# Forgetting attention: a loop over pairs of heads replaced by one unrolled sequence of 64 steps

**Trace summary.** The page is one execution under the profiler, slowest core; times in us unless marked ns, Lnnn a source line. Parts: engine busy times, 40 slices in busy tenths (PEclk is TensorE's granted clock), DMA queues, the critical chain, the costliest instruction groups (busy, mean ns, idle before and its releaser), DMA issues. The chain is left out here.

```text
span 4107.9 us, 48749 instructions
## 1 busy us (share of the span) xinstructions
PE 3841.0 (94%) x18759; PEld 3124.4 (76%) x18759; DVE 2171.4 (53%) x2860; ACT 1506.5 (37%) x2382; POOL 412.6 (10%) x354
## 2 busy tenths in 40 slices
PE   7999888889999999999988889999999999977999
PEld 5788655667788878887778867888888887866887
DVE  4998444556543454445844555344344644355653
ACT  4564444444332332222622223223343323244322
POOL 2672122210000000001221200000000000000000
PEclk9999899999999999999998989999999999988999
DMA  5334532323333333333300023333222333400332
GB/s 170 86 123 131 166 100 94 105 74 91 89 90 96 97 93 98 95 99 88 105 14 0 0 77 102 95 95 94 92 82 78 97 98 88 137 18 10 93 97 87
DMA packets 588884, 364.06 MB, mean 89 GB/s; under 512 B 16647, under 2 KB 570455, under 8 KB 588199
## 3 DMA queue, kind: packets, MB, share of 16 engines
q1 hardware_dynamic: 583136, 349.67, 28.6%
q10 hardware_dynamic: 5575, 11.97, 0.8%
HBM read 345.70 MB, written 15.89 MB: 88 GB/s over the span
## 5 line engine op out<-in xcount | busy, mean ns | idle before, releaser
L1144 PE MATMUL later_bank<-arena 128*128 128x512 f32 (+1 forms) x6792 | 1449.4, 375 | 31.8 <-DVE arena L1117 27.2
L1144 PEld LDWEIGHTS later_bank<-arena 128*128 128x128 f32 x6792 | 1204.9, 190 | 271.8 <-DVE arena L1117 40.3
L1144 PE MATMUL middle_bank<-arena 128*128 128x512 f32 x4944 | 1141.8, 392 | 24.9 <-DVE arena L2596 9.9
L1109 ACT ACTIVATE arena<-arena 128x1024 fp32r<-128x1024 f32 (+2 forms) x526 | 545.2, 1037 | 1594.1 <-PE later_bank L1144 769.8
L1144 PEld LDWEIGHTS middle_bank<-arena 128*128 128x128 f32 x4944 | 927.2, 188 | 241.3 <-DVE arena L1117 26.6
L1117 DVE TENSOR_TENSOR arena<-arena 128x1024 fp32r<-128x1024 f32 (+2 forms) x526 | 639.5, 1216 | 568.9 <-ACT arena L1109 568.0
L1144 PE MATMUL front_bank<-arena 128*128 128x512 f32 (+3 forms) x1776 | 353.5, 360 | 14.0 <-DVE arena L1117 10.4
L1144 PEld LDWEIGHTS front_bank<-arena 128*128 128x128 f32 (+1 forms) x1776 | 295.9, 190 | 67.2 <-DVE arena L1117 12.9
L1292 POOL TENSOR_TENSOR arena<-arena 128x512 f32<-128x512 f32 x120 | 178.1, 1484 | 154.3 <-ACT arena L1497 137.6
L1626 DVE SCALAR_TENSOR_TENSOR arena<-arena,columns 128x512 f32<-128x512 f32 x120 | 131.6, 1152 | 4.3 <-DVE arena L1569 0.8
L1603 DVE SCALAR_TENSOR_TENSOR arena<-front_bank,columns,arena 128x510 f32<-128x510 f32 (+1 forms) x224 | 126.4, 625 | 4.0 <-ACT arena L1433 3.2
(11 more groups left out here) (486 smaller groups left out, 3741.5 us busy)
## 6 DMA issues: line engine op xcount, KB each, us to landing
arena<-in_w_in SPq DMA_DIRECT2D x90, 512.0 KB, 3.8
arena<-in_ffn_w_gate SPq DMA_DIRECT2D x76, 512.0 KB, 3.7
arena<-in_ffn_w_up SPq DMA_DIRECT2D x76, 512.0 KB, 3.7
arena<-in_w_mlp SPq DMA_DIRECT2D x64, 512.0 KB, 3.9
arena<-in_w_ada SPq DMA_DIRECT2D x48, 512.0 KB, 5.3
arena<-in_ffn_w_down SPq DMA_DIRECT2D x48, 512.0 KB, 3.7
ssd_cum_rows<-scratch_cum SPq DMA_DIRECT2D x64, 256.0 KB, 6.0
arena<-in_gm_w_in SPq DMA_DIRECT2D x32, 512.0 KB, 3.8
```

The lines of the kernel that those rows point to most:

```text
L1109: act.activation(self.high[q % self.AHEAD][:, 0:kb * cols], self.raw[g % RING][:, 0:kb * cols], ACT.Copy).then_inc(self.high_done, 1)
L1144: ins = pe.matmul(out, still, moving, start=first and n_pass == 0, stop=last and n_pass == 2)
```

**Timings so far.**

| what | before |
| --- | --- |
| median of 3 runs | 4117.29 us (4116.6 to 4123.46) |
| the profiled execution | 4109.66 us |
| its span in the profile | 4107.9 us |
| TensorE busy (matmul) | 3841.0 us (94%) |
| VectorE busy | 2171.4 us (53%) |
| ScalarE busy | 1506.5 us (37%) |
| GpSimd busy | 412.6 us (10%) |

**Task.**

```python
def forgetting_attention_mixer(h, w_qkvf, b_f, w_o):
    ...
    log_f = jax.nn.log_sigmoid((f_logit + b_f).astype(jnp.float32))
    cum = jnp.cumsum(log_f, axis=1).transpose(0, 2, 1)
    scale = HEAD_DIM_3 ** -0.5
    neg = jnp.finfo(jnp.float32).min
    outs = []
    for blk in range(seq // Q_BLOCK):
        q0 = blk * Q_BLOCK
        q1 = q0 + Q_BLOCK
        qb = q[:, q0:q1]
        kb = k[:, :q1]
        vb = v[:, :q1]
        logits = jnp.einsum("bqhd,bkhd->bhqk", qb, kb,
                            preferred_element_type=jnp.float32) * scale
        logits = logits + cum[:, :, q0:q1, None] - cum[:, :, None, :q1]
        mask = jnp.arange(q0, q1)[:, None] >= jnp.arange(q1)[None, :]
        logits = jnp.where(mask, logits, neg)
        p = jax.nn.softmax(logits, axis=-1)
        outs.append(jnp.einsum("bhqk,bkhd->bqhd", p.astype(vb.dtype), vb))
    o = jnp.concatenate(outs, axis=1).reshape(bsz, seq, D_MODEL)
    return o @ w_o
```

**Change tried.** The 64 steps (8 pairs of 8) are written out one after another, and step m has one place in every engine's sequence, with the scores 2 steps ahead and the turning 3 steps behind, across the borders of the pairs. The halves now alternate. The scores read the 64 rows of q and k that belong to the half, and a second product, of the identity with the mask, is accumulated onto the last 128 columns. VectorE adds the decays, takes the maximum and inverts each step's sum; GpSimd multiplies the probabilities by the inverse before they are turned. The product with v has v as its stationary operand and gives the output by features in one of two banks, from which ScalarE writes the high part and VectorE the low part of each pair. There are 6 buffers of probabilities instead of 4; the staged q, the copy of the output and its transposes are gone. In the diff, the declarations of semaphores and two counts of constants (5 becomes 4) are left out.

```diff
--- before.py
+++ after.py
@@ -2164,7 +2164,7 @@
 class Fox:
 
 
-    NJ = 2 * CH
+    NJ, BUFS, SCORES_AHEAD, TURN_AFTER = 2 * CH, 6, 2, 3
 
     def __init__(self, rg, cum_dram):
         self.rg, self.cum_dram, ins = rg, cum_dram, rg.core.ins
@@ -2176,24 +2176,23 @@
         self.v = arena.f(FIRST_AT + 2 * DB, DB).rearrange("p (c b) t -> p c (b t)", c=CH)
         self.cum_k = arena.f(SECOND_AT, FH)
         spare = FIRST_AT + 3 * DB
-        self.s = [arena.f(spare + n, 1)[:, 0, :] for n in range(4)]
-        self.p_t = [arena.f(spare + 4 + n, 1)[:, 0, :] for n in range(2)]
-        self.q_b = arena.f(spare + 6, 2)
+        self.s = [arena.f(spare + n, 1)[:, 0, :] for n in range(self.BUFS)]
+        self.p_t = [arena.f(spare + self.BUFS + n, 1)[:, 0, :] for n in range(2)]
         self.f_raw, self.f_abs, self.cum, self.ones = (arena.f(spare + n, 1)[0:FH, 0, :] for n in range(4))
-        self.o = self.q
-        self.o_whole, self.o_low, self.o_high = arena.f(FIRST_AT + DB, DB), arena.r(FIRST_AT + DB, DB), arena.r(FIRST_AT + 2 * DB, DB)
+        self.o_high, self.o_low = arena.r(FIRST_AT, DB), arena.r(FIRST_AT + DB, DB)
         self.one = rg.few(1, FH)
         self.cum_q = rg.few(CH * FH).rearrange("p (c h) -> p c h", c=CH)
         self.causal = rg.few(P)
         self.top = [rg.few(1) for n in range(4)]
...
         rhs = [lambda k: self.into.parts(k)]
         chunks = [lambda k, c=c: self.into.parts(k, slice(c * P, (c + 1) * P)) for c in range(CH)]
@@ -2208,8 +2207,9 @@
     def connect(self, flow, into, out):
         self.flow, self.into, self.out = flow, into, out
 
-    def step(self, j):
-        return j // CH, j % CH
+    def step(self, m):
+
+        return m // self.NJ, m % 2, m % self.NJ // 2
 
     def rows(self, half):
         return slice(self.DH * half, self.DH * half + self.DH)
@@ -2233,22 +2233,17 @@
         pool.affine_select(out=self.causal, in_=self.causal, compare_op=ALU.is_ge, fill=NEG3, base=0, pattern=[[-1, P]],
                            channel_multiplier=1).then_inc(self.made, 1)
         flow.wait_product(pool, self.fj, 0)
-        pool.memset(self.q_b, 0.0).then_inc(self.made, 1)
         pool.memset(self.ones, 1.0).then_inc(self.made, 1)
-        pool.wait_ge(self.made, 5)
-        pool.sem_inc(self.scored, NJ)
-        flow.wait_emptied(pool, self.qj, DB - 1)
-        with pool.Fori(0, DB) as b:
-            pool.wait_ge(self.scored, b * NJ + NJ)
-            for half in range(2):
-                rows = self.rows(half)
-                pool.tensor_copy(self.q_b[rows, half:half + 1, :], at(self.q[rows, :, :], b)).then_inc(self.staged, 1)
-                pool.wait_ge(self.staged, b * 2 + (half + 1))
+        for m in range(DB * NJ):
+            n = (self.step(m)[2] + 1) * P
+            buf = self.s[m % self.BUFS][:, 0:n]
+            pool.wait_ge(self.inverted, m + 1)
+            pool.tensor_scalar(buf, buf, self.rden[:, m % NJ:m % NJ + 1], None, ALU.mult).then_inc(self.normed, 1)
 
     def tensor(self, pe):
         rg, core, flow, NJ, DH, step = self.rg, self.rg.core, self.flow, self.NJ, self.DH, self.step
         banks = rg.banks
-        score_bank, pt_bank, o_bank, cum_bank = (banks[0], banks[1], banks[7]), banks[2:4], banks[6], banks[7]
+        score_banks, pt_banks, o_banks, cum_bank = (banks[0], banks[1], banks[4]), banks[2:4], banks[6:8], banks[7]
         stat, stat_t = rg.banks[6], rg.banks[7]
         flow.multiply(pe, self.fj, lambda n: self.into.mean(pe, stat, rg.acc))
         flow.multiply(pe, self.qj)
@@ -2262,58 +2257,50 @@
         flow.wait_emptied(pe, self.vj, D // 256 * CH - 1)
         flow.wait_emptied(pe, self.kj, DB - 1)
         pe.wait_ge(self.cum_taken, 1)
-        pe.sem_inc(self.spread, 2)
-
-        def scores(b, j):
-            half, i = step(j)
-            pe.wait_ge(self.s_masked, b * NJ + (j + 1))
-            pe.matmul(score_bank[j % 3][:, 0:(i + 1) * P], self.q_b[:, half, i * P:(i + 1) * P], at(self.k, b)[:, :, 0:(i + 1) * P],
-                      start=True, stop=True).then_inc(self.scored, 1)
-
-        def turn(b, j):
-            half, i = step(j)
-            pe.wait_ge(self.exps, b * NJ + (j + 1))
-            pe.wait_ge(self.p_copied, b * NJ + (j + 1))
+
+        def scores(m):
+            b, half, i = step(m)
+            rows, bank = self.rows(half), score_banks[m % 3]
+            if m >= 3:
+                pe.wait_ge(self.s_masked, m - 2)
+            pe.matmul(bank[:, 0:(i + 1) * P], self.q[rows, b, i * P:(i + 1) * P], self.k[rows, b, 0:(i + 1) * P], start=True, stop=False)
+            pe.matmul(bank[:, i * P:(i + 1) * P], core.ident[:], self.causal, start=False, stop=True).then_inc(self.scored, 1)
+
+        def turn(m):
+            i = step(m)[2]
+            pe.wait_ge(self.normed, m + 1)
+            if m >= 2:
+                pe.wait_ge(self.p_copied, m - 1)
             for n in range(i + 1):
-                ins_ = pe.transpose(pt_bank[j % 2][:, n * P:(n + 1) * P], self.s[j % 4][:, n * P:(n + 1) * P], core.ident[:])
+                ins_ = pe.transpose(pt_banks[m % 2][:, n * P:(n + 1) * P], self.s[m % self.BUFS][:, n * P:(n + 1) * P], core.ident[:])
             ins_.then_inc(self.p_turned, 1)
 
-        def weighted_sum(b, j):
-            half, i = step(j)
-            if j == 0:
-                pe.wait_ge(self.o_ready, b + 1)
-            pe.wait_ge(self.p_copied, b * NJ + (j + 3))
+        def weighted_sum(m):
+            b, half, i = step(m)
+            if m % NJ == 0 and b >= 2:
+                pe.wait_ge(self.low_done, b - 1)
+            pe.wait_ge(self.p_copied, m + 1)
+            at_col = b * P + half * DH
             for n in range(i + 1):
-                ins_ = pe.matmul(o_bank[:, j * DH:(j + 1) * DH], self.p_t[j % 2][:, n * P:(n + 1) * P], self.v[:, n, bass.ds(b * P + half * DH, DH)],
-                                 start=n == 0, stop=n == i)
+                ins_ = pe.matmul(o_banks[b % 2][self.rows(half), i * P:(i + 1) * P], self.v[:, n, at_col:at_col + DH],
+                                 self.p_t[m % 2][:, n * P:(n + 1) * P], start=n == 0, stop=n == i)
             ins_.then_inc(self.pv_done, 1)
 
-        with pe.Fori(0, DB) as b:
-            pe.wait_ge(self.staged, b * 2 + 2)
-            for j in range(3):
-                scores(b, j)
-            for j in range(NJ):
-                turn(b, j)
-                if j + 3 < NJ:
-                    scores(b, j + 3)
-                if j:
-                    weighted_sum(b, j - 1)
-            weighted_sum(b, NJ - 1)
-        pe.wait_ge(self.o_ready, DB + 1)
-        pe.wait_ge(self.p_copied, NJ * DB + 2)
-        for kb in range(DB):
-            if kb >= 2:
-                pe.wait_ge(self.o_taken, kb - 1)
-            for c in range(CH):
-                ins_ = pe.transpose(pt_bank[kb % 2][:, c * P:(c + 1) * P], self.o[:, kb, c * P:(c + 1) * P], core.ident[:])
-            ins_.then_inc(self.o_turned, 1)
-        pe.wait_ge(self.o_taken, DB)
+        last = DB * NJ
+        for m in range(-self.SCORES_AHEAD, last + self.TURN_AFTER + 1):
+            if m + self.SCORES_AHEAD < last:
+                scores(m + self.SCORES_AHEAD)
+            if 0 <= m - self.TURN_AFTER < last:
+                turn(m - self.TURN_AFTER)
+            if 0 <= m - self.TURN_AFTER - 1:
+                weighted_sum(m - self.TURN_AFTER - 1)
+        pe.wait_ge(self.s_masked, last)
         flow.multiply(pe, self.outj)
 
     def scalar(self, act):
         rg, core, flow, NJ, DH, step = self.rg, self.rg.core, self.flow, self.NJ, self.DH, self.step
         fj, qj, kj, vj, outj = self.jobs
-        pt_bank, cum_bank = rg.banks[2:4], rg.banks[7]
+        pt_banks, o_banks, cum_bank = rg.banks[2:4], rg.banks[6:8], rg.banks[7]
         self.into.root(act, rg.banks[6])
         flow.split_high(act, fj.step0 + 2)
         flow.wait_emptied(act, fj, 0)
...
@@ -2338,33 +2325,23 @@
             flow.split_high(act, vj.step0 + s + 2)
         act.wait_ge(self.cum_turned, 1)
         act.activation(self.cum_q.rearrange("p c h -> p (c h)"), cum_bank[:, 0:CH * FH], ACT.Copy).then_inc(self.cum_taken, 1)
-        act.sem_inc(self.p_copied, 2)
-
-        def copy_turned(b, j):
-            half, i = step(j)
-            n = (i + 1) * P
-            act.wait_ge(self.p_turned, b * NJ + (j + 1))
-            if j >= 2:
-                act.wait_ge(self.pv_done, b * NJ + (j - 1))
-            act.activation(self.p_t[j % 2][:, 0:n], pt_bank[j % 2][:, 0:n], ACT.Copy).then_inc(self.p_copied, 1)
-
-        with act.Fori(0, DB) as b:
-            for j in range(NJ):
-                half, i = step(j)
-                n = (i + 1) * P
-                act.wait_ge(self.top_ready, b * NJ + (j + 1))
-                if j == 0:
-                    act.wait_ge(self.o_ready, b + 1)
-                act.activation(self.s[j % 4][:, 0:n], self.s[j % 4][:, 0:n], ACT.Exp, bias=self.top[j % 4],
-                               accum_out=self.den[:, j:j + 1]).then_inc(self.exps, 1)
```

(85 more changed lines are left out.)

**Forecast.** Work order, not an engine, bounded the 173 us stretch; with overlap, TensorE's 14.6 us a pair makes 117 us, plus 6 us fill and drain, 123 us, 50 us less: 4068 us, range 4050 to 4092.

**Outcome.** Run time went down by 0.58%.

The change made the kernel faster by about half of what was forecast: 4092.87 us (median of 5 runs, 4091.66 to 4102.02) against 4121.01 us for the kernel before (5 runs), a ratio of 0.9942 with a 95% interval of 0.9928 to 0.9955. The ratio makes 24 us less (19 to 30 by its interval), the medians are 28.1 us apart; the upper end of the forecast's range was 4092 us.

The account below looks back on a forecast made before the run.

Parts of the forecast that it names:

- What bounded the kernel before: Loop over eight head pairs and transposes behind: work order, no engine, limits some 173 us; one pair takes 20.25 us.
- the missing tail: After the loop, from 3774: about 9 us in which each pair is turned, copied and split, dropped by the change.
- TensorE sets the step, at 14.6 us a pair: In the loop: TensorE's 12.3 us at full clock plus mask products, 14 to 15.4 us a pair; 117 us in all.
- The mask: In the loop: two added 128-column products a step, at most 0.39 us, likely half; 1.6 to 3.1 us a pair.
- The clock: In the loop: 1.00 where TensorE always has work, so 14.61 us busy at 0.84 becomes 12.3 us a pair.
- Six microseconds of filling and draining: At the ends of the overlapped loop: some 6 us to fill and drain the pipeline, added to 117 us.
- GpSimd, the rival: Loop multiplication, slowed by memory shared with VectorE: 22 us a pair, kernel about 4126 us; slower overall given 0.03.

**Why the prediction promised twice the gain.**

The main cause of the outcome: the change lets the pairs of heads (8 steps each) overlap, so that TensorE, which had waited some 5 of every 20 us, is almost never idle in the loop, and it drops the transposes behind it. The stretch from the first scores to the output product fell from 171.4 to 150.4 us. The forecast wanted 123. It fell short by 27 us because the same change made TensorE alter the shape of its products three times a step, 26.6 us in all, and left it at half clock for 30 us, 13.8 us in all. With all products in one shape both were gone, and the stretch was 109.9 us; with the idle time ahead of the loop filled the second alone was gone, and it was 136.6 us. The two make 40.4 us; some 13 of them were made up for by terms that the forecast set too high, 8.2 us for the price of a pair in one shape (13.58 us, not 14.6) and 4.8 us for filling and draining.

- What bounded the kernel before. The forecast said that the order of the work did, not an engine, and that overlap and the missing tail would shorten the stretch. That was right: a pair went from 20.25 to 16.91 us at full clock, and the output product began 150.4 us instead of 171.4 us after the first scores. How the gain divides between overlap, the missing transposes and the division on GpSimd was not run apart; it is read from the two traces.
- TensorE sets the step, at 14.6 us a pair. The engine was right, and its price was the step that failed: the pair took 16.91 us. The price was taken from the busy time of the kernel before (14.61 us in 20 at a clock of 0.84), in which every product of the loop fills 128*128 of the array and most weight loads run under the product before. The changed kernel has scores over 64 rows and a product with v of 64 columns, and the forecast put nothing for changing between them. With both made 128*128, and as many instructions and columns, the pair took 13.58 us, less than the 14.6 forecast, and 3.33 us less than 16.91: 8 times 3.33 = 26.6 us over the loop. With only the scores widened it took 15.37, with only the other product 15.86 us. The narrow products themselves are no slower: four more products with v cost 0.44 us in the narrow shape and 0.45 in the full one, and only a fixed 0.12 to 0.20 us is added once to each group of them. The page TensorEngine Tiling (Array Packing) of the Trainium skill (Key Properties) states that changing the tiling mode, and not just the tile, drains TensorE. The trace fits this: at each change of shape the weight load waits 0.17 us or more and starts together with its product, and a change costs 0.12 to 0.19 us.
- The mask, now two more TensorE instructions a step, adds 1.6 to 3.1 us a pair. This held: without the mask product a pair at full clock took 14.77 instead of 16.91 us, 2.1 us less.
- The clock. The sum took full clock for granted, since TensorE would have work all the time. That step failed too: from about 3619 to 3649 us the granted clock was 0.50 with TensorE busy throughout. With TensorE's idle 1.4 us ahead of the first scores filled by eight small products, the clock stayed at 1.00 and the stretch was 136.6 us, 13.8 us less; the median fell from 4092.87 to 4079.15 us.
- Six microseconds of filling and draining were too many. With that gap filled, the pairs at 16.92 us and the clock at 1.00, the stretch of 136.6 us leaves 1.2 us for it.
- The sum closes: forecast 8 x 14.6 + 6 = 123 us; measured 8 x 16.91 + 1.2 + 13.8 = 150.3 us.
- GpSimd, the rival that would have ended the time on the other side, did not slow down: its multiplication took 1.56 us for 512 columns against the 1.83 us read from the kernel before, beside a VectorE that was busy 11 of 20 us.

**What to carry to other kernels.**

When a change cuts a product to the rows or columns of one head, price the change of shape and not only the columns: read whether the weight load still starts ahead of its product, and count the changes a step. A half-filled product saved nothing by itself here, so padding it to the full shape is worth a thought where TensorE is the limit (13.58 instead of 16.91 us a pair, measured with products that mix two heads; a kernel that pads with zero rows and gives the right result in this order was not run). Where a loop of such products follows a short wait, look at the granted clock in short stretches: filling the wait was worth 14 us, and leaving the mask product out of the loop made its stretch 27.5 us longer, through the clock.

**What the runs showed of the hardware.**

- TensorE stayed at a granted clock of 0.50 with no idle time for 30 us in the kernel after, for some 20 us when the product with v had 128 columns, and for over 125 us without the mask product. In the kernel before, which idles far more but has only 128*128 products, the clock came back to 1.00 in six to seven microseconds after the fall at the first scores:

```profile
3613.00:3619.00 6.00, 4.01 (x12) 2.33 (x12) 4.08 (x11) 3.64 (x9) 0.00 (x0) 0.50 0.00 1
3619.00:3620.00 1.00, 1.00 (x7) 0.95 (x6) 0.66 (x1) 0.25 (x1) 0.00 (x0) 0.76 0.00 0
```

With scores over 128 rows it did not fall in two kernels with the same 1.37 us gap, and in a third, without the mask product, it fell for about 3 us. So in these profiles, once it had fallen, the clock stayed low for 20 us or more with 64-row scores; with scores over 128 rows it stayed low for under 7 us at the start of the loop. Whether a given gap lets the clock fall varied between these kernels, and each was looked at in one profile; why it is so no run shows.
- So less work can be slower: the stretch took 177.9 us without the mask product and 150.4 us with it, the kernel 4124.84 us against 4092.87 us.
- Here a float32 product over 64 rows took as long as one over 128. Two instructions of 512 columns, the kernel's 64-row scores, last 1.12 us by the profile, the 128-row scores behind another shape 1.13 us; and two added blocks of 128 keys cost 0.42 us in either. The page TensorE: Matmul & The Clock Gate of the Trainium skill (Why this matters for your kernels) says the same of 32 rows, that a single such product takes the time of a full one and the gain lies in running several at once. No two products ran at once here.
